# Attention outputs computed feature-major, with V stationary and the two heads of a pair on the partition halves of one bank

**Profile.** The page is one execution under the profiler, slowest core; times in us unless marked ns, Lnnn a source line. Parts: engine busy times, 40 slices in busy tenths (PEclk is TensorE's granted clock), DMA queues, the critical chain, the costliest instruction groups (busy, mean ns, idle before and its releaser), DMA issues.

```text
span 1922.0 us, 22962 instructions
## 1 busy us (share of the span) xinstructions
PE 1855.8 (97%) x8651; PEld 1537.6 (80%) x8651; DVE 1058.1 (55%) x1295; ACT 713.9 (37%) x804; POOL 222.3 (12%) x137
## 2 busy tenths in 40 slices
PE   7898999999999999999999999999999999999997
PEld 5787877888888788877888888888887788888876
DVE  7647645444444587765444444477755444444455
ACT  4316534343433312244344333332223443433342
POOL 1600000000000467600000000022610000000000
PEclk9879999999999999999999999999999999999998
DMA  4310023333233321122333323332213333333332
GB/s 160 110 50 1 32 79 88 109 88 107 69 91 105 93 61 44 45 75 79 101 96 87 95 77 104 97 93 66 66 45 88 88 87 109 87 89 101 91 97 71
DMA packets 280028, 159.51 MB, mean 83 GB/s; under 512 B 7776, under 2 KB 278016, under 8 KB 279968
## 3 DMA queue, kind: packets, MB, share of 16 engines
q1 hardware_dynamic: 278912, 155.44, 28.2%
q0 software_dynamic: 624, 1.67, 0.3%
q10 hardware_dynamic: 432, 1.57, 0.2%
HBM read 156.56 MB, written 2.10 MB: 83 GB/s over the span
## 4 chain that ended last, share of the span: by engine, by line
PE 93%; DVE 4%; ACT 1%; issue 1%; DMA 0%; POOL 0%; DVEq 0%; SPq 0%; ACTq 0%
PE ps L794 29%; PE ps L796 28%; PE ps L795 28%; PE ps L981 2%; PE ps L1171 1%; PE ps L966 1%; PE ps L943 1%; DVE wlo L1278 1%; DVE rstd L1320 1%; DMA raw<-in_nsa_w_in_dram 0%; DVE act_lo L1308 0%; PE ps L1198 0%; DVE acc L1387 0%; PE ps L854 0%; DVE acc L1377 0%
## 5 line engine op out<-in xcount | busy, mean ns | idle before, releaser
L794 PE MATMUL ps<-act_hi,whi 128*128 128x512 f32 x1764 | 701.6, 398 | 38.4 <-DVE act_lo L1310 22.9
L795 PE MATMUL ps<-act_lo,whi 128*128 128x512 f32 x1764 | 694.7, 394 | 0.0
L796 PE MATMUL ps<-act_hi,wlo 128*128 128x512 f32 x1764 | 694.6, 394 | 0.0
L1278 DVE TENSOR_TENSOR wlo<-raw,whi 128x2048 fp32r<-128x2048 f32 (+1 forms) x157 | 360.8, 2298 | 218.1 <-ACT whi L497 217.0
L794 PEld LDWEIGHTS ps<-act_hi,whi 128*128 128x128 f32 x1764 | 336.6, 191 | 117.5 <-issue 32.4
L795 PEld LDWEIGHTS ps<-act_lo,whi 128*128 128x128 f32 x1764 | 336.4, 191 | 71.1 <-issue 1.2
L796 PEld LDWEIGHTS ps<-act_hi,wlo 128*128 128x128 f32 x1764 | 336.0, 190 | 71.4
L497 ACT ACTIVATE whi<-raw 128x2048 fp32r<-128x2048 f32 (+1 forms) x165 | 310.3, 1881 | 202.4 <-PE ps L796 201.9
L1292 DVE TENSOR_TENSOR t<-ps,rstd 128x512 f32<-128x512 f32 (+1 forms) x151 | 103.6, 688 | 233.2 <-PE ps L796 232.9
L794 PE MATMUL ps<-hid_hi,whi 128*128 128x512 f32 x528 | 208.0, 394 | 0.0
L796 PE MATMUL ps<-hid_hi,wlo 128*128 128x512 f32 x528 | 207.0, 392 | 0.0
(11 more groups left out here) (343 smaller groups left out, 1613.1 us busy)
## 6 DMA issues: line engine op xcount, KB each, us to landing
raw<-in_ffn_w_gate_dram SPq DMA_DIRECT2D x44, 512.0 KB, 3.9
raw<-in_ffn_w_up_dram SPq DMA_DIRECT2D x44, 512.0 KB, 5.1
raw<-in_w_gate_upffn_dram SPq DMA_DIRECT2D x44, 512.0 KB, 4.8
raw<-in_ffn_w_down_dram SPq DMA_DIRECT2D x32, 384.0 KB, 3.1
raw<-in_conv_w_pw_dram SPq DMA_DIRECT2D x24, 512.0 KB, 4.3
raw<-in_w_in_dram SPq DMA_DIRECT2D x24, 512.0 KB, 4.6
raw<-in_ffn_w_down_dram SPq DMA_DIRECT2D x32, 320.0 KB, 3.6
raw<-in_nsa_w_in_dram SPq DMA_DIRECT2D x14, 512.0 KB, 4.7
```

The costliest lines, as they stand in the source:

```text
L794: pe.matmul(out, lhs[0], rhs[0], start=start, stop=False)
L795: pe.matmul(out, lhs[0], rhs[1], start=False, stop=False)
L796: return pe.matmul(out, lhs[1], rhs[0], start=False, stop=stop)
L1278: ve.tensor_tensor(wlo[:, n % 2, a], raw[:, n % 2, a], whi[:, n % 2, a].bitcast(F32), ALU.subtract)\
```

**Starting point.**

- time, median of 3 runs: 1923.76 us (1920.2 to 1928.8)
- profiled execution: its time, its span: 1923.76 us, 1922.0 us
- PE, PEld busy: 1855.8 us (97%), 1537.6 us (80%)
- DVE, ACT, POOL busy: 1058.1, 713.9, 222.3 us
- chain that ended last, by engine: PE 93%, DVE 4%, ACT 1%, issue 1%
- chain, L981 (products with V) and L966 (transposes): 2% and 1% of the span
- stage 163 to 230 us: PE, DVE, ACT, POOL busy: 65.42, 46.72, 45.81, 2.48 us of 67
- granted TensorE clock, mean: 0.976

**Reference program.**

```python
def nsa_pool_mixer(h, w_in, ...):
    q, kc, vc, ks, vs, kw, vw, gate, u = jnp.split(h @ w_in, cuts, axis=-1)
    o_cmp, p_cmp = compressed_branch(q, kcmp, vcmp, slopes)
    o_sel = selected_branch(q, kv_heads(ks), kv_heads(vs), idx, slopes)   # softmax(q k - slope * dist) v
    o_win = window_branch(q, kv_heads(kw), kv_heads(vw), slopes)
    g = jax.nn.sigmoid(gate...)
    o = g[..., 0:1] * o_cmp + g[..., 1:2] * o_sel + g[..., 2:3] * o_win
    o = o.transpose(0, 3, 1, 2, 4).reshape(b, s, NSA_WIDTH)
    return jnp.concatenate([o, y_pool], axis=-1) @ w_out
```

**Modification.** In the products with V, V's 64 columns of a key group are stationary and the transposed probabilities move; head g of the pair writes partitions 64g to 64g + 63 of bank 7, and the two heads alternate. So features are on partitions and tokens on columns, and the factors have to be there per column: GpSimd multiplies reciprocal and gate and spreads them to 64 columns per head, TensorE multiplies the result with the identity into bank 7, ScalarE copies that out, and then bank 7 is used for the products. VectorE's reciprocal moves ahead of its copies. The compressed branch is computed in the same layout. The 16 transposes at the end are gone, and the rows of the output weight are reordered on the host.

```diff
 GpSimd
-            for r in range(1, HPG):
-                biases_of(r)
+            def spread_factors(p):
+                pool.wait_ge(sem("rec_set"), p + 1)
+                if p:
+                    pool.wait_ge(sem("r_ready"), p)
+                r, b = p // 2, p % 2
+                gates = g_tm[:, :, :].rearrange("p b (g c) -> p g b c", g=GR)[:, :, :, 3 * r + 1 + b]
+                pool.tensor_tensor(rg[:, :, :].rearrange("p b (g d) -> p g b d", g=GR),
+                                   rec[:, :, :].unsqueeze(3).broadcast_to([P, GR, TB, DH]),
+                                   gates.unsqueeze(3).broadcast_to([P, GR, TB, DH]), ALU.mult).then_inc(sem("rg_set"), 1)
+            biases_of(1)
+            for p in range(2 * HPG):
+                spread_factors(p)
+                if p % 2 and p < 4:
+                    biases_of(2 + p // 2)
 ScalarE
             for p in range(2 * HPG):
                 copy_pt(p, 0)
+                act.wait_ge(sem("r_ready"), p + 1)
+                act.activation(factor, ps[7][:, :], ACT.Copy).then_inc(sem("r_copied"), 1)
                 if p < 2 * HPG - 1:
                     exps(p + 1, 0)
                 copy_pt(p, 1)
...
-                act.wait_ge(sem("oT_ready"), k + 1)
-                cast(act_hi[:, k], ps[4 + k][:, :], "o_hi")
+                act.wait_ge(sem("o_added"), 2 * k + 2)
+                cast(act_hi[:, k], acc[:, k], "o_hi")
 TensorE
-            for b in range(TB):
+            for r in range(HPG):
                 for g in range(GR):
-                    ins = pe.matmul(ps[b][:, g * 256:(g + 1) * 256], pc_t[:, g, b * P:(b + 1) * P], vbd[:, g],
+                    ins = pe.matmul(ps[r][g * DH:(g + 1) * DH, :], vbd[:, g, r * DH:(r + 1) * DH], pc_t[:, g],
                                     start=True, stop=True)
...
-            def weighted(p, g):
-                u, b = 2 * p + g, p % 2
-                pe.wait_ge(sem("pt_v"), u + 1)
-                pe.wait_ge(sem("pt_a"), 2 * u + 2)
-                if p and g == 0:
+            def weighted(p):
+                b = p % 2
+                pe.wait_ge(sem("pt_v"), 2 * p + 2)
+                pe.wait_ge(sem("pt_a"), 4 * p + 4)
+                pe.wait_ge(sem("r_copied"), p + 1)
+                start_of = {0: 0, 1: 512, 3: 896, 2: 1024}
+                for kb in range(TB):
+                    w = S - kb * P
+                    for g in range(GR):
+                        h = slice(g * DH, (g + 1) * DH)
+                        ins = pe.matmul(ps[7][h, kb * P:], v_tm[:, b, kb, h], pts[g][:, start_of[kb]:start_of[kb] + w],
+                                        start=kb == 0, stop=kb == TB - 1, skip_group_check=True)
+                        if kb == TB - 1:
+                            ins.then_inc(sem("pv_ready"), 1)
+            def repeat_factors(p):
+                pe.wait_ge(sem("rg_set"), p + 1)
+                if p:
                     pe.wait_ge(sem("pv_out"), p)
-                start_of = {0: 0, 1: 512, 3: 896, 2: 1024}
-                for qb in range(TB):
-                    for kb in range(qb + 1):
-                        o, c = start_of[kb] + (qb - kb) * P, g * 256 + qb * DH
-                        ins = pe.matmul(ps[7][:, c:c + DH], pts[g][:, o:o + P], v_tm[:, b, kb, g * DH:(g + 1) * DH],
-                                        start=kb == 0, stop=kb == qb)
-                ins.then_inc(sem("pv_ready"), 1)
+                for b in range(TB):
+                    ins = pe.matmul(ps[7][:, b * P:(b + 1) * P], rg[:, b], ident[:, :], start=True, stop=True)
+                ins.then_inc(sem("r_ready"), 1)
...
                 transposed(p, 0)
                 if p + 2 < pairs:
                     first_scores(p + 2)
+                repeat_factors(p)
                 transposed(p, 1)
-                weighted(p, 0)
                 if p + 2 < pairs:
                     second_scores(p + 2)
-                weighted(p, 1)
-            pe.wait_ge(sem("o_added"), pairs)
-            for k in range(4):
-                for b in range(TB):
-                    ins = pe.transpose(ps[4 + k][:, b * P:(b + 1) * P], acc[:, b, k * P:(k + 1) * P], ident[:, :])
-                ins.then_inc(sem("oT_ready"), 1)
+                weighted(p)
 VectorE
             def factors(p):
                 ve.wait_ge(sem("p_ready"), 2 * p + 2)
...
-                seq.link(ve.reciprocal(rec[:, :, :], sm[:, p % 2]))
-                seq.link(ve.tensor_tensor(rg[:, :, :], rec[:, :, :], gates, ALU.mult))
+                if p:
+                    ve.wait_ge(sem("rg_set"), p)
+                ve.reciprocal(rec[:, :, :], sm[:, p % 2]).then_inc(sem("rec_set"), 1)
             def scale_out(p):
                 ve.wait_ge(sem("pv_ready"), 2 * p + 2)
                 if p:
                     ve.wait_ge(sem("o_added"), p)
-                ve.tensor_tensor(otmp, ps[7][:, :].rearrange("p (g b d) -> p g b d", g=GR, b=TB),
-                                 rg[:, :, :].unsqueeze(3).broadcast_to([P, GR, TB, DH]), ALU.mult)\
-                    .then_inc(sem("pv_out"), 1)
+                ve.wait_ge(sem("r_copied"), p + 1)
+                ve.tensor_tensor(otmp, ps[7][:, :], factor, ALU.mult).then_inc(sem("pv_out"), 1)
...
             for p in range(pairs):
                 if p:
                     scale_out(p - 1)
+                factors(p)
                 copy_pt(p, 0)
...
                 if p:
                     add_out(p - 1)
-                factors(p)
```

More of the change, by code:

```diff
@@ L168, in program @@
              ("biast", [P, 2, S], F32), ("s_sb", [P, 2, 1280], F32),
-             ("pt", [P, 1280], F32), ("acc", [P, TB, NH * DH], F32), ("mx", [P, 2, GR, TB], F32),
+             ("pt", [P, 1280], F32), ("acc", [P, HPG, S], F32), ("mx", [P, 2, GR, TB], F32),
              ("nmx", [P, 2, GR, TB], F32), ("sm", [P, 2, GR, TB], F32), ("rec", [P, GR, TB], F32),
-             ("rg", [P, GR, TB], F32), ("cmx", [P, 32], F32), ("csm", [P, 32], F32),
+             ("rg", [P, TB, P], F32), ("cmx", [P, 32], F32), ("csm", [P, 32], F32),
          ])
-        otmp = t2[:, 0].rearrange("p (g b d) -> p g b d", g=GR, b=TB)
+        otmp, factor = t2[:, 0], t2[:, 1]
         def flat(v):
@@ L1513, in factors @@
                 ve.wait_ge(sem("p_ready"), 2 * p + 2)
-                r, b = p // 2, p % 2
-                seq.link(ve.reciprocal(rec[:, :, :], sm[:, p % 2]))
-                gates = g_tm[:, :, :].rearrange("p b (g c) -> p g b c", g=GR)[:, :, :, 3 * r + 1 + b]
-                seq.link(ve.tensor_tensor(rg[:, :, :], rec[:, :, :], gates, ALU.mult))
+                if p:
+                    ve.wait_ge(sem("rg_set"), p)
+                ve.reciprocal(rec[:, :, :], sm[:, p % 2]).then_inc(sem("rec_set"), 1)
             def scale_out(p):
@@ L1532, in add_out @@
                     ve.wait_ge(sem("o_added"), p)
-                r = p // 2
-                o = acc[:, :, :].rearrange("p b (g r d) -> p g b r d", g=GR, r=HPG)[:, :, :, r, :]
-                ve.tensor_tensor(o, o, otmp, ALU.add).then_inc(sem("o_added"), 1)
+                ve.tensor_tensor(acc[:, p // 2], acc[:, p // 2], otmp, ALU.add).then_inc(sem("o_added"), 1)
             def pooled(gi):
@@ L1575, in _ @@
             for k in range(4):
-                low(act_lo[:, k], ps[4 + k][:, :], act_hi[:, k], "o_hi", k + 1, "o_lo")
+                low(act_lo[:, k], acc[:, k], act_hi[:, k], "o_hi", k + 1, "o_lo")
             def late(q, name, bias=None, ahead=0):
@@ L1991, in laid_out @@
         return a.reshape(S, -1, P).transpose(2, 1, 0)
+    if name == "mix_w_out":
+        a = a.copy()
+        a[0, 0:NH * DH] = a[0, 0:NH * DH].reshape(GR, HPG, DH, D).transpose(1, 0, 2, 3).reshape(NH * DH, D)
     if name == "nsa_w_in":
```

**Effect.** The edit cost 0.83% of the run time.

The kernel with the change takes 1940.72 us (four runs, 1940.2 to 1941.6) against 1925.33 us of the kernel before in the same series: ratio 1.0083, 95% interval 1.0058 to 1.0107. It is slower by about 15 us.

The account below looks back on a forecast made before the run. A ring of waits in the attention loop, 10.2 us per pair, was to set the pace: 74.9 us, 9 more than before, after a start about 6 us later; sum about 15 us more, 1939 us, range 1930 to 1957.

Parts of the forecast that it names:

- a ring of waits through the repeated factors: Attention loop: a circle of waits from repeating the factors through exponentials, products with V and spreading sets the pace, 10.2 us per pair.
- Overlap of the halves: Products with V: the two partition halves work together, staggered by one record, 2.8 us per pair, a gain of some 1.7 us.
- The first products were expected 6 us later: Loop start: first products with V wait for first exponentials, spreading and the circle of waits' first part, about 6 us later.
- seven times 10.2: Attention loop: seven rounds of 10.2 us each, with the last products and scaling 74.9 us, 9 more than before.
- Nothing to 3.7 us: Compressed branch: its columns double, which costs between nothing and 3.7 us.
- The block transposes saved at the end: After the attention loop: the transposes dropped there lay beside a weight split; no gain for them entered the sum.

**Why the time came out as forecast, and what the forecast had wrong.**

The forecast was 1939 us with a range of 1930 to 1957; measured were 1940.7 us against 1925.3 us before. The size was right, the account of it only in part.

**The main cause.** The change moves all products with V behind the second scores of the pair after next. Before, the first head's 2.2 us of products stood ahead of those scores, and in that time VectorE emptied the banks that the scores go into. The kernel before shows this on the chain of TensorE (L981 products, L943 second scores) and in the timeline of VectorE, whose passes (L1487) fall into the first head's products:

```profile
200.22 2.18 PE ps L981 x20
202.39 0.83 PE ps L943 x12
...
209.36 2.18 PE ps L981 x20
```

```profile
200.85 0.68 DVE L1487 CUSTOM_DVE_ANT_0 s_sb<-ps,wsum 128x512 f32<-128x512 f32 x1
201.46 0.55 DVE L1487 CUSTOM_DVE_ANT_0 s_sb<-ps,wsum 128x384 f32<-128x384 f32 x1
```

Now TensorE waits there for VectorE: 10.2 us over six pairs, where the kernel before waits not at all. With the factors left out altogether and this order kept, the kernel still took 1935.1 us (ratio 1.0055, 1.0036 to 1.0075); with the products also put back to where they had stood, one head's on either side of the second scores, 1925.0 us (1.0003, 0.9990 to 1.0016), although they then took twice as long; with them ahead of the second scores and alternating, 1923.6 us, so alternating did not need the new place. By these medians the place of the products accounts for some 10 of the 15 us; in the profiled executions the first two of these kernels differ by 5.6 us at the next norm. This was shown without the factors; the old place with the factors kept was not tried.

**How the place costs time.** The wait by itself uses up about what the halving of the products gains: without the factors a full-clock round took 9.0 us in the new order, 9.15 us in the kernel before and 9.33 us with one head's products on either side of the scores. What made the new order the slowest of these three was the clock. Five of its eight pairs had products of 3.5 to 4.0 instead of 2.3 us, 7.7 us in all, and its loop ended 7.5 us later than that of the kernel before; with one head on either side the granted clock was 1.00 from 170 to 230 us. Why the clock fell in the one order and not in the other was not isolated.

**The step that failed: a ring of waits through the repeated factors decides.** The forecast added up 10.2 us for a ring of repeated factors, ScalarE's copy, exponentials, copies, products, scaling, reciprocal, spreading, and expected it to set the pace by itself. Three of seven rounds took 10.0 us, and ScalarE is on their chain; two took 11.4 to 11.5 us and began with products at the low clock, and the last two took 9.2 and 8.9 us. With the factors' copy put behind the exponentials a full-clock round still took 9.77 us (1934.8 us in all), because the path through VectorE and the second scores is almost as long. The ring of the forecast does not contain the second scores, and nothing in it asks what they wait for once the products no longer stand ahead of them. By the medians the factor path is the smaller part: leaving it out, or only taking the copy out of the exponentials' way, moved the median by about 6 us, with intervals that overlap that of the full change. In the profiled executions 2.7 and 1.6 us of this lie ahead of the next norm, and the rest in code that was not changed. At the full clock leaving the factors out does take a round from 10.0 to 9.0 us; but then five instead of three of the eight pairs had slow products, which gave much of that back.

**The balance of the loop.** Its end moved by 10.9 us. The products with V fell from some 36 us for eight pairs (about 4.5 each) to 23.7, a gain of 12.6; repeating the factors adds 9.1 (eight times 1.1 to 1.2); idle time grew from 1.6 to 16.4 us, 14.8 more. That is 11.3 by these rows, near the 10.9 measured. Without the low clock the products would have fallen by another 5.1 us.

**Overlap of the halves: right, and better than estimated.** 2.8 us per pair were estimated, 2.3 measured at the full clock; the heads' records start together, not staggered by one. With the heads one after the other the kernel took 1953.6 us, 13 more. The Trainium skill (TensorE: Matmul & The Clock Gate, Part 3: Packing small matmuls) has three products of 32 columns on different column groups at 2.38 times the speed of one after the other. The runs here agree in kind, for two halves of 64 columns in plain f32: 4.6 us with the second scores between the two heads' products, 2.3 us alternating, twice as fast.

**The clock: not in the forecast.** In the loop with its breaks the granted clock was 0.93 instead of 1.00, and the products of three of the eight pairs took about 4.0 instead of 2.3 us, 5.1 us in all. Two of the three begin a round of 11.4 to 11.5 us, 1.4 us more than the full-clock rounds of 10.0 us; the third begins the last round. The first output panel began at half rate, 2.2 us. Another 3.3 us come later, in code that was not changed, where one stretch of 50 us in the second block has a clock of 0.90 instead of 0.97; why was not tested. With extra products put on TensorE ahead of its wait the clock stayed at 1.00 in the loop and the time at 1940.3 us, but these products lay on the path themselves (a round of 10.77 us), so the clock's own share stays open.

**The saved transposes and the slow panel.** In the kernel before, the 16 block transposes kept TensorE busy for 2.0 us between the loop and the output panel, and the panel ran at 0.23 us per product from its first record on. Without them TensorE sat idle for 4.2 us, and six to twelve of the panel's first products took 0.43 us. That was so in every kernel without the transposes, also where the loop had a clock of 1.00 or no break at all. So the panel's loss goes with the missing transposes and not with the breaks in the loop; putting them back was not tried.

**Terms that offset each other.** The first products were expected 6 us later and came 2.7 us later (166.28 instead of 163.63 us), because the first repeating did not have to wait as long as assumed (it started at 161.5 us, right behind the scores); the 2.2 us of the first panel and the 3.3 us later on were not expected. With the start sized right alone the forecast would have been some 3 us lower, with those two alone 5.5 us higher. The rounds agree in sum, 71.0 us against seven times 10.2, though only three of the seven are those of the ring. So that the forecast came within 2 us is in part luck.

**The compressed branch and the end.** "Nothing to 3.7 us" for twice the columns: nothing, 3.68 against 3.72 us. The block transposes saved at the end lay beside a weight split, as said: from the end of the last addition to the first product of the output panel are 2.7 us in both. What the panel then lost is told above.

**What to carry to other kernels.**

Before merging work of two queue positions into one, look at what the first position was covering: read which engine has to finish something while it runs, and price that wait. Work on a busy engine can be worth more as a cover than its halving gains: without the factors, 4.6 us in the old place gave 1925.0 us, 2.3 us in the new one 1935.1 us. Read the granted clock along with the rounds: at the full clock the first of these two had the longer round, 9.33 against 9.0 us. And when a new ring of waits seems to set the pace, look for the second-longest path before crediting the ring with all of the loss.

**What the runs showed of the hardware.**

- Two plain f32 products with 64 stationary columns each, on the two partition halves of one PSUM bank, run fully side by side: records start 0.00 to 0.03 us apart, and for 512 columns follow each other every 0.46 us at the full clock. A product's two records do not hold up the other head's.
- Even issued one head after the other, the second head's first record started at 181.52 us, 0.8 us before the first head's last had ended.
- With a wait of TensorE of up to 1.7 us ahead of the scores in each round, the granted clock was 1.00 from 180 to 200 us, 0.89 from 200 to 210 us and 0.93 over the loop. With the factors left out and waits of up to 1.9 us it was 0.84 from 170 to 190 us; with waits of up to 1.4 us and six more products per round, 1.00 over the loop.
- After 4.2 us without work TensorE ran six to twelve of the next 512-column products every 0.43 instead of 0.23 us, in every kernel that left this gap; where 2.0 us of transposes stood in it, none.
- GpSimd multiplies two spread operands into 128x512 in 1.04 us, about as long as its plain bias product took (two in 2.04 us).
